# FFN up projection: seven products of quarters in place of eight, with the sums on GpSimd, in groups of 4, 4, 4, 4, 3 and 3 pairs

### Which function is being tuned?

```python
def conv_ffn(x, prev_u, g_ffn, w_up, conv_w, conv_b, w_down):
    T = x.shape[1]
    u = rms_norm(x, g_ffn) @ w_up
    up = jnp.concatenate([prev_u, u], axis=1)
    c = conv_w[0] * up[:, :T] + conv_w[1] * up[:, 1:T + 1] + conv_w[2] * up[:, 2:T + 2] + conv_b
    a, b = jnp.split(c, 2, axis=-1)
    out = (jax.nn.silu(a) * b) @ w_down
    return x + out, up[:, -(CONV_W - 1):]
```

### What does the change do?

The first two pairs stay as they were. From the third on, the two halves of a pair and the two halves of the 1024 features form a 2 x 2 matrix of quarters of the weights, and the two halves of the tokens (544 each) with the two halves of the features form one of the activations. Their product is made of seven products of quarters with sums and differences (Winograd's form of Strassen's scheme) in place of eight. The sums of activations are made once, the sums of weights for each pair on GpSimd (`weight_sums`); the sums of products are made in the eviction on VectorE and by GpSimd (`pair_sums`), which also applies the row scale. Each product is 2 chunks of 272 tokens x 4 blocks of features x 3 passes. One weight scale for the pair, from its sum of squares, stands for two scales from the largest element. The groups become 4, 4, 4, 4, 3 and 3 pairs, and the down projection has weight tiles of its own (`wd`).

```diff
 TILES = [7, 6, 5, 8, 4, 3, 2, 1, 0]
-GROUPS = [8, 7, 7]
+GROUPS = [4, 4, 4, 4, 3, 3]
+PLAIN = 2
+QUAD = 272
+HALF = 2 * QUAD
+PLAIN_BLOCKS = 2 * KB + 2 * PLAIN
...
+    squares = sb3("squares", [P, D], BF16)
+    wd = [[sb3(f"wd_{'hl'[h]}{s}", [P, max(GROUPS), P], F32R) for h in range(2)] for s in range(2)]
     s3m = ExitStack()
     sb3m, _ = alloc(s3m)
...
+        def weight_sums(q, stage):
+
+            for h in range(2):
+                pool.wait_ge(S[f"w3_s{h}"], stage * 16 + (64 + 16 * 9))
+            low, high = wraw3[0], wraw3[1]
+            pool.tensor_tensor(s_raw[1][:], low[:, 0:4, :], low[:, 4:8, :], ALU.add).then_inc(S["ss_d"], 1)
+            pool.tensor_tensor(s_raw[2][:], low[:, 0:4, :], high[:, 0:4, :], ALU.subtract).then_inc(S["ss_d"], 1)
+            pool.wait_ge(S["ss_d"], q * 4 + 1)
+            pool.tensor_tensor(s_raw[0][:], s_raw[1][:], high[:, 0:4, :], ALU.subtract).then_inc(S["ss_d"], 1)
+            pool.wait_ge(S["ss_d"], q * 4 + 3)
+            pool.tensor_tensor(s_raw[3][:], high[:, 4:8, :], s_raw[0][:], ALU.subtract).then_inc(S["ss_d"], 1)
+
+        def normalize(h, n):
+
+            cols = slice(2 + HALF * n, 2 + HALF if n == 0 else TU)
+            pool.tensor_tensor(ub[h][:, cols], ub[h][:, cols], rstd4[:, cols.start - 2:cols.stop - 2], ALU.mult
+                               ).then_inc(S["sr_d"], 1)
+
...
+            def pair_sums(i, more):
+                q = i + q0
+                if more:
+                    pool.wait_ge(S["sl_d"], q * 7 + 7)
+                    weight_sums(q + 1, i + (stage0 + 1))
+                pool.wait_ge(S["state_d"], i * 2 + (2 * (q0 + PLAIN) + 2))
+                pool.wait_ge(S["sa_d"], q * 6 + 4)
+                pool.wait_ge(S["sv_d"], q * 8 + 4)
+                whole = T_P - HALF
+                pool.tensor_tensor(ub[0][:, 2 + HALF:2 + T_P], u_three[:, 0:whole], p_five[:, 0:whole], ALU.add)
+                pool.tensor_tensor(ub[0][:, T_P + 4:TU], u_three[:, whole:HALF], p_five[:, whole:HALF], ALU.add
+                                   ).then_inc(S["sr_d"], 1)
+                pool.wait_ge(S["sr_d"], q * 7 + 1)
+                normalize(0, 1)
+                pool.wait_ge(S["sa_d"], q * 6 + 6)
+                pool.tensor_tensor(ub[0][:, 2:2 + HALF], u_three[:], p_four[:], ALU.add).then_inc(S["sr_d"], 1)
+                pool.wait_ge(S["sr_d"], q * 7 + 3)
+                normalize(0, 0)
+                pool.tensor_tensor(u_two[:], u_two[:], p_five[:], ALU.add).then_inc(S["sr_d"], 1)
+                pool.wait_ge(S["sv_d"], q * 8 + 6)
+                normalize(1, 0)
+                pool.wait_ge(S["sv_d"], q * 8 + 8)
+                normalize(1, 1)
+
+            with pool.Fori(0, n - 1) as i:
...
+        def operand(o, part, k, c):
+
+            n1, n2 = slice(QUAD * c, QUAD * c + QUAD), slice(HALF + QUAD * c, HALF + QUAD * c + QUAD)
+            if o in (1, 2, 3):
+                return tt[(1, 0, 2)[o - 1]][part][:, k, n1]
+            kb, tok = ((k, n1), None, None, None, (k, n2), (4 + k, n1), (4 + k, n2))[o]
+            return x2s[part][:, kb, tok]
+
+        def product(q, o, bank, free):
+
+            pe.wait_ge(S["sl_d"], q * 7 + (o + 1))
+            for c in range(2):
+                free(c)
+                for k in range(4):
+                    for x3, (a, b) in enumerate(PASSES):
+                        r = mm(bank[c][:, 0:QUAD], sp7[o][a][:, k, :], operand(o, b, k, c), k == 0 and x3 == 0,
+                               k == 3 and x3 == 2)
+                r.then_inc(S["st_f"], 1)
+
+        def free_after(name, value):
+            return lambda c: pe.wait_ge(S[name], value + c)
+
...
+        def seven(i, q0, gi, more):
+            q = i + q0
+            begins = isinstance(i, int) and i == 0
+            plain_done = lambda c: pe.wait_ge(S["up_free"], 6 * PLAIN + 6)
+            down_done = lambda c: pe.wait_ge(S["dn_free"], 24 * gi + 3)
+            product(q, 0, banks_x, plain_done if begins and gi == 0 else free_after("sv_d", q * 8 + (3 - 8)))
+            if begins and gi == 0:
+                pe.wait_ge(S["tq_l"], 12)
+            product(q, 1, banks_y, down_done if begins else free_after("sv_d", q * 8 + (7 - 8)))
+            product(q, 2, banks_z, down_done if begins else free_after("sv_d", q * 8 + (5 - 8)))
+            if more:
+                pe.wait_ge(S["fp_d"], q + (6 + 1))
+                mm(psT[:, 2:3], ones_b[:], peak_b[:, 3:4], True, True).then_inc(S["fp_f"], 1)
+            product(q, 3, banks_x, free_after("sa_d", q * 6 + 1))
+            if begins and gi == 0:
+                pe.wait_ge(S["tq_l"], 13)
+            product(q, 4, banks_y, free_after("sv_d", q * 8 + 1))
+            product(q, 5, banks_z, free_after("sa_d", q * 6 + 3))
+            product(q, 6, banks_y, free_after("sa_d", q * 6 + 5))
...
+            pe.wait_ge(S["sv_d"], 8 * q0)
+            pe.wait_ge(S["sa_d"], 6 * q0)
...
+        def square_sums(q, stage):
+
+            for h in (1, 0):
+                act.wait_ge(S[f"w3_s{h}"], stage * 16 + (64 + 16 * 9))
+                wait(act, "wq_d", q * 2 + (1 - h))
+                act.activation(squares[:], wraw3[h][:].rearrange("p k c -> p (k c)"), ACT.Square,
+                               accum_out=w_sum[:, h:h + 1]).then_inc(S["wq_d"], 1)
+
+        def seven_high(q, o):
+
+            if o in (1, 2, 3, 6):
+                act.wait_ge(S["ss_d"], q * 4 + 4)
+            wait(act, "st_f", q * 14 + (2 * o + 2 - 14))
+            act.wait_ge(S["fs_d"], q * 5 + (6 * PLAIN + 5))
+            src = (wraw3[1][:, 0:4, :], s_raw[0][:], s_raw[1][:], s_raw[2][:], wraw3[0][:, 4:8, :], wraw3[1][:, 4:8, :],
+                   s_raw[3][:])[o]
+            copy(sp7[o][0][:], src, scale=f_scale[:, 0:1]).then_inc(S["sh_d"], 1)
+
...
+            def keep(q, o, out, bank, free, value):
+                for c in range(2):
+                    act.wait_ge(S["st_f"], q * 14 + (2 * o + c + 1))
+                    if c == 0:
+                        wait(act, free, value)
+                    copy(out[:, QUAD * c:QUAD * c + QUAD], bank[c][:, 0:QUAD], scale=f_inv[:, 0:1]
+                         ).then_inc(S["sa_d"], 1)
+
+            def seven(i, prev, follows):
+                q, f = i + q0, i + ff
+                act.wait_ge(S["fi_d"], f + 1)
+                if prev:
+                    seven_high(q, 6)
+                elif gi == 0:
+                    act.wait_ge(S["up_f"], 6 * PLAIN)
+                    copy(x2s[0][:, 0:4, HALF:T], t_last).then_inc(S["tq_h"], 1)
+                keep(q, 0, p_one, (psS[:, 0:512], psS[:, 512:1024]), "sv_d", q * 8 + (6 - 8))
+                if prev:
+                    act.wait_ge(S["sr_d"], q * 7)
+                    first_tap(1, f - 1)
...
+                if follows == "up":
+                    square_sums(q + 1, i + (stage + 1))
...
+        def two_taps(h, f):
+
+            b = f + FB * h
+            dve.wait_ge(S["ct_a"], f * 2 + (h + 1))
+            dve.scalar_tensor_tensor(ct[h][:], ub[h][:, 1:TU - 1], taps[1][:, bass.ds(b, 1)], ct[h][:],
+                                     ALU.mult, ALU.add).then_inc(S["c1_d"], 1)
+            gap = TU - 2 - T_P
+            dve.tensor_copy(edges[:, :, b].rearrange("p (a r) -> p a r", r=2),
+                            ub[h][:, T_P:T_P + 2 * gap].rearrange("p (a r) -> p a r", r=gap)[:, :, 0:2]
+                            ).then_inc(S["edge_d"], 1)
+            dve.wait_ge(S["c1_d"], f * 2 + (h + 1))
+            dve.scalar_tensor_tensor(ct[h][:], ub[h][:, 0:TU - 2], taps[0][:, bass.ds(b, 1)], ct[h][:],
+                                     ALU.mult, ALU.add).then_inc(S["u_free"], 1)
...
+            def evict(q, o, bank, kept, outs):
+                for c in range(2):
+                    dve.wait_ge(S["st_f"], q * 14 + (2 * o + c + 1))
+                    for out, a, b in outs[c]:
+                        r = dve.scalar_tensor_tensor(out, bank[c][:, a:b], f_inv[:, 0:1], kept[:, QUAD * c + a:QUAD * c + b],
+                                                     ALU.mult, ALU.add)
+                    r.then_inc(S["sv_d"], 1)
...
+            def seven(i, prev, follows):
+                q, f = i + q0, i + ff
+                if prev:
+                    two_taps(0, f - 1)
+                    seven_low(q, 6)
+                    two_taps(1, f - 1)
+                elif gi == 0:
+                    dve.wait_ge(S["tq_h"], 5)
+                    scaled_rest(x2s[1][:, 0:4, HALF:T], t_last, 1.0, x2s[0][:, 0:4, HALF:T]).then_inc(S["tq_l"], 1)
+                dve.wait_ge(S["sa_d"], q * 6 + 2)
+                wait(dve, "sv_d", q * 8)
+                evict(q, 1, banks, p_one, whole(u_two, 0))
+                if prev:
+                    gate_product(f - 1)
+                if follows == "up":
+                    add_squares(q + 1)
+                    root_scale(q + 1)
+                    for o in range(2):
+                        seven_low(q + 1, o)
```

(198 more changed lines are left out.)

434 lines of the change are left out of this document (240 added, 194 removed).

### What did one profiled run look like?

One profiled execution on the slowest core, in us unless ns is written; L12 is line 12 of the kernel. 1 busy time (PEld: TensorE's weight loads), 2 busy tenths in 40 slices (PEclk: granted clock), 3 DMA queues, 4 the chain that ended last, 5 costly groups with the idle time before them and its releaser, 6 DMA issues.

```text
span 1900.3 us, 31172 instructions
## 1 busy us (share of the span) xinstructions
PE 1776.8 (94%) x12029; PEld 1311.1 (69%) x12029; DVE 1134.2 (60%) x2345; ACT 777.2 (41%) x1326; POOL 104.4 (5%) x176
## 2 busy tenths in 40 slices
PE   5989999999999999986999989999999999999997
PEld 3556666666666565655999966668976679766797
DVE  6465656656475757667553487774257753477621
ACT  5546555565555655656212244441013321132311
POOL 3110101010010000000000000000000000000011
PEclk9989999999999999997999999999999999999999
DMA  6250607051313132212342201111111111111121
GB/s 189 85 162 15 182 1 195 1 137 60 93 59 92 59 82 69 56 62 80 106 136 93 80 23 56 44 55 45 44 45 44 44 49 40 45 52 47 42 86 47
DMA packets 151098, 137.93 MB, mean 73 GB/s; under 512 B 7800, under 2 KB 133858, under 8 KB 150992
## 3 DMA queue, kind: packets, MB, share of 16 engines
q1 hardware_dynamic: 134176, 78.29, 15.2%
q0 software_dynamic: 16816, 58.18, 9.6%
HBM read 109.24 MB, written 27.21 MB: 72 GB/s over the span
## 4 chain that ended last, share of the span: by engine, by line
PE 76%; DVE 8%; ACT 6%; issue 5%; DMA 4%; POOL 1%; DVEq 0%; SPq 0%; ACTq 0%; POOLq 0%
PE bank L747 42%; PE psS L747 16%; PE psO L747 11%; PE psT L963 2%; DMA cum_s<-c_scr 2%; DMA gate<-gate_scr 1%; ACT sc L1384 1%; DVE sc L1873 1%; PE psT L747 1%; ACT pT_h L1152 1%; DVE peak_w L1615 1%; PE bank L775 1%; DMA x_tm<-in_x_prompt 1%; DVE m_a L1980 0%; ACT k_tm L1152 0%
## 5 line engine op out<-in xcount | busy, mean ns | idle before, releaser
L747 PE MATMUL bank<-xn_hi,w_h 128*128 128x364 f16 (+1 forms) x984 | 315.8, 321 | 7.6 <-DVE xn_lo L1602 2.4
L747 PE MATMUL bank<-xn_lo,w_h 128*128 128x364 f16 (+1 forms) x984 | 315.2, 320 | 0.0
L747 PE MATMUL bank<-xn_hi,w_l 128*128 128x364 f16 (+1 forms) x984 | 314.9, 320 | 0.0
L747 PE MATMUL psS<-x_h,wf_l 128*128 128x364 f16 (+1 forms) x528 | 167.5, 317 | 0.0
L747 PE MATMUL psS<-x_h,wf_h 128*128 128x364 f16 (+1 forms) x528 | 167.5, 317 | 0.0
L747 PE MATMUL psS<-x_l,wf_h 128*128 128x364 f16 (+1 forms) x528 | 167.5, 317 | 0.0
L1520 ACT ACTIVATE ct<-u,vecs 128x1090 f32<-128x1090 f32 x44 | 57.1, 1297 | 259.0 <-DVE u L2097 233.4
L747 PEld LDWEIGHTS bank<-xn_hi,w_h 128*128 128x128 f16 x984 | 97.1, 99 | 70.8 <-issue 9.6
L747 PEld LDWEIGHTS bank<-xn_hi,w_l 128*128 128x128 f16 x984 | 97.1, 99 | 56.6 <-issue 1.8
L747 PEld LDWEIGHTS bank<-xn_lo,w_h 128*128 128x128 f16 x984 | 97.2, 99 | 49.5 <-issue 1.5
L1602 DVE SCALAR_TENSOR_TENSOR pT_l<-psT,pT_h 128x1024 f16<-128x1024 f32 (+8 forms) x72 | 54.4, 756 | 117.9 <-ACT pT_h L1152 117.7
(11 more groups left out here) (371 smaller groups left out, 4197.3 us busy)
## 6 DMA issues: line engine op xcount, KB each, us to landing
wraw<-in_w_up SPq DMA_DIRECT2D x44, 512.0 KB, 3.9
wraw<-in_w_in SPq DMA_DIRECT2D x41, 512.0 KB, 7.7
gate<-gate_scr POOLq DMA_DIRECT2D x16, 544.0 KB, 4.5
wraw<-in_w_down SPq DMA_DIRECT2D x16, 448.0 KB, 3.8
cum_s<-c_scr POOLq DMA_DIRECT2D x8, 544.0 KB, 8.5
x_scr<-xT POOLq DMA_DIRECT2D x8, 544.0 KB, 7.7
sqq<-rt_scr SPq DMA_DIRECT2D x16, 272.0 KB, 4.3
sqk<-rt_scr SPq DMA_DIRECT2D x16, 272.0 KB, 5.5
```

The source lines that it names most:

```text
L747: return pe.matmul(out, w, x, start=first, stop=last, **kw)
```

### How long did it take before?

| what | value |
|---|---|
| time, median of 3 | 1902.83 us |
| span of the profiled execution | 1900.3 us |
| TensorE matmuls busy | 1776.8 us, 94% |
| VectorE busy | 1134.2 us, 60% |
| ScalarE busy | 777.2 us, 41% |
| GpSimd busy | 104.4 us, 5% |
| share of TensorE in the chain that ended last | 76% |
| 1133 to 1300 us of the span (up projection): PE, DVE, ACT, POOL busy | 164.47, 128.85, 73.21, 0.00 us of 167.00 |
| the same stretch: granted clock of TensorE | 1.00 |

### What did the forecast say?

TensorE was taken to bound the changed stretch; saved columns, group ends, switch and scale waits summed to -53 + 44 + 10 + 10 = +11 us. It predicted 1917 us, range 1890 to 1950, slower 0.66.

### What happened to the run time?

Slower: a run takes 8.8% more time than it did.

The changed kernel takes 2066.79 us (median of 4 runs, 2063.21 to 2071.9) against 1901.99 us for the kernel before: a ratio of 1.0876, interval 1.0852 to 1.09, or some 165 us more. I had predicted 1917 us.

The account below looks back on a forecast made before the run.

Parts of the forecast that it names:

- Matmul time: TensorE in 20 pairs: 272-column matmuls every 0.116 us, a pair from 22.1 to 19.5 us, removing up to 53 us.
- Group ends: TensorE stalls before the down projection: four ends about 7 us each, two about 8 us, 44 us added.
- Waits inside a group: Weight-scale peak comes only after the previous pair's second convolution: 1 to 2 us on eight pairs, 10 us together.
- GpSimd's price: Pool's sums: 544 elements take 0.53 us or more; at twice VectorE's pace, some 2 us more per steady pair.
- The switch: From plain to seven products, with splits and token sums queued on VectorE: about 10 us once.

Follow-up runs that it names:

- both cuts: Changed kernel with GpSimd's sums on 8 columns from the second group on and one weight scale for all pairs: 1935.77 us, ratio 1.0181.

### Why was the prediction wrong?

The forecast that it would be slower was right; the size (11 us more by the sum, 15 us in the number given) was a tenth of the 165 us measured. The main cause of the outcome is what GpSimd's sums do to a pair, together with the per-pair weight scale (a sum of squares that TensorE spreads) that waits at the end of the same chain. In the changed kernel a pair takes 25.5 us, against 22.2 us before. With GpSimd's pair work cut to 8 columns from the second group on, the kernel took 1998.0 us in place of 2066.8 us; with one weight scale for all pairs as well, 1935.8 us, and a pair took 19.4 us without a gap on TensorE. The second cost is the small groups: alone, on the kernel before, they made it 1954.9 us in place of 1899.9 us. The third is the switch to seven products, some 39 us by the stages of the trace.

- **Matmul time: right.** I put a matmul of 272 columns at 0.116 us and a pair at 19.5 us, so a saving of up to 53 us. The pitch measured 0.116 us and an unhindered pair 19.4 us. In the changed kernel waits and the low clock took more than this saving.
- **Group ends: near in the sum, by other parts.** I put 44 us on six ends, 7 to 8 us each, since too few matmuls of the down projection are left to hide a tail of about 11 us (eviction, convolution, gate and split of the last pair). The groups alone cost 55 us, but the wait for the tail was only 3.4 to 4.9 us an end, 23 us in all; the rest was waits that I did not name (8.7 us for the next pairs' weight scale, 6.5 us for evictions of the down projection) and in part the low clock (0.97 in a down projection). With the quarters, TensorE waits twice at an end (3.1 and 5.7 us in one): also for the last evictions, which come after a GpSimd addition.
- **Waits inside a group: the step that failed.** "I put 1 to 2 us on each of eight pairs, 10 us together." TensorE waited 4.8 to 7.0 us at each of these eight, 45 us together, and ran at the 1.2 GHz level of its clock behind the wait. That the scale waits for the previous pair's convolution was right; what I did not put in is that GpSimd's sums delay that convolution and the work around it. With GpSimd's pair work cut to 8 columns, the eight waits were 1.9 to 2.5 us. The number of pairs was too small too: I left out the first pair of each of the five later groups, whose successor's weights are loaded only then. TensorE waited 4.1 to 5.2 us at each, 23 us together (5.16 us at 1316 us, with VectorE idle before it).
- **GpSimd's price: the wrong kind of price, and not in the sum.** I asked how long a sum of 544 columns is, and put 2 us more on a pair at twice VectorE's pace. Undisturbed, 512 columns do take 1.26 us. What I left out is that VectorE and GpSimd exclude each other: two taps that took 2.8 us alone took 4.85 us beside the weight sums, a pass over 2 columns went from 0.22 us to 1.09 us, a low part of 512 columns from 0.77 to 1.01 us. Cutting the weight sums alone gave 34 us, cutting the pair sums alone 20 us, both 69 us. How much of this is exclusion and how much the mere length of the sums stays open: with the weight sums cut, the eight waits behind the taps fell by 12.6 us, and the five for the weights' load, where none of VectorE's taps stands beside the sums, by 11.5 us.
- **The low clock: not in the sum at all.** Behind a wait of 6.2 us, 17 matmuls started 0.225 us apart on average in place of 0.116 us: about 1.9 us per wait, some 25 us over 13 waits (an estimate from one group of four, 52 slow matmuls). The down projections and the first pairs come on top (granted clock 0.94 in one down projection, 0.83 to 0.85 in the first four pairs).
- **The switch: too small.** I put 10 us on it. The first two pairs alone grew from 49.6 to 73.8 us, by waits for low parts (4.7, 3.0 and 3.6 us), with low parts of token sums queued among them on VectorE, and by 9.3 us for the first sum of squares. The first two pairs of seven products took 59.6 us, with one wait of 12.7 us for a token sum in them, against 44.6 us for two pairs before. Together that is some 39 us more. With GpSimd's work from the second group on cut and one scale for all pairs, these stages still took 73.7 and 58.7 us.

The order of the work is a true part of it: with GpSimd's work cut, TensorE still waited 36 us for the scale, and taking the scale out then gave 62 us. But taken out alone, with GpSimd's sums whole, the scale gave only 18 us, since TensorE then waited 47 us for the bank of the last eviction, and that eviction for a GpSimd addition. What stays open is how far a better order would bring the whole change, or seven products in the old groups of 8, 7 and 7; neither was run.

### What carries over to other kernels?

Work given to an idle GpSimd was not free for VectorE here (two taps went from 2.8 to 4.85 us): before moving float32 sums there, count VectorE's passes with two SBUF inputs that will stand beside them, add a GpSimd instruction's length to those on the critical chain, and ask which load the sums hold back. When several engines sit in one loop near their limits, removing the last wait shows the next one (one weight scale for all pairs ended 68 us of waits inside the pairs, and 47 us came in their place for the last eviction); price the loop as a whole, with the slower clock after each wait. And smaller groups turn a tail that was hidden into one that is paid at each end (23 us of waits at six ends).

### What did the runs show of the hardware that was not expected?

- VectorE and GpSimd took turns instruction by instruction, and even a VectorE pass over 2 columns waited out a GpSimd instruction (one that began at 1495.16 us ended at 1496.32 us, the GpSimd work beside it at 1496.30 us): 1086 ns on average, 223 ns before. That pass has one SBUF input; the Trainium skill, "SBUF — State Buffer", section "SBUF: two separate sides", counts VectorE's instructions in a two-port mode to those that take the lock, and no run here shows which mode it ran in. VectorE's evictions from PSUM with one SBUF input were not slowed (mean 497 ns with GpSimd's full work, 498 ns with it cut).
- GpSimd slows too: a sum of 512 columns took 1.26 us alone and, over the 20 of one line, 1.69 us on average. The Trainium skill, "GPSIMD Engine Reference", section "Elementwise — side-by-side cycle accounting", has 4497 ns for a two-input sum of 2048 columns; a quarter of it, 1.12 us, is an estimate by that page, and the trace's 1.26 us lies near.
- Behind a wait of 6.2 us TensorE ran at the 1.2 GHz level (granted clock 0.50) for 3.8 us of work, and then at the 2.4 GHz level again; in a group of four pairs without a wait, with both cuts, the granted clock stayed at 1.00.
